# A kernel of three model blocks on one core: the first block's three output layers in Strassen's form, and a feed-forward tile's sums moved earlier on VectorE

### What is the reference?

```python
# first block, ahead of its mixture of 16 experts
g_a, g_b = jnp.split(jax.nn.sigmoid(gates + b_merge_gate[l]), 2, axis=-1)
merged = g_a * (y_a @ w_proj_a[l]) + g_b * (y_b @ w_proj_b[l])     # "pa", "pb"
x = x + g1 * (merged @ w_out[l])                                   # "wo"
h2 = modulate(rmsnorm(x, norm2_g[l]), sh2, sc2)
x = x + g2 * expert_choice_ffn(h2, w_router[l], w_exp_gate[l], w_exp_up[l], w_exp_down[l])

# second block, its end
f = rms_norm(h, ffn_norm_g[i]) @ w_ff1[i]                          # "ff1", 1024 to 4096
h = h + jnp.square(jax.nn.relu(f)) @ w_ff2[i]                      # "ff2", 4096 to 1024
```

### What does the change do?

The three output layers of the first block become seven-product stages as well. "pa" and "wo" compute their first pair as four plain block products, and the other three in seven; "pb" computes all four pairs in seven (`plain=False`). The gate, the join and the residual addition run on VectorE over a finished pair, two chunks at once, from an SBUF buffer. The class for seven products is made general: banks rotate over all eight, ScalarE copies product 4 out of its bank, and ScalarE alone evicts the plain pair. In "ff2", `sums(1)` is called after product 4 of the first tile, ahead of `third(1)`, and no longer after product 5 and behind `third(1)`. The first tile's products are taken in the order 1, 2, 7, 4, 6, 5, 3.

```diff
-    def joined(eng, ps, ch, t0, t1):
-        nc.vector.tensor_tensor(gb[:, ch, :], ps, gb[:, ch, :], ALU.mult).then_inc(core.dve_step.sem, core.dve_step.add(1))
-
-        nc.vector.wait_ge(core.dve_step.sem, core.dve_step.at(ch + 1))
-        return nc.vector.tensor_tensor(ga[:, ch, :], ga[:, ch, :], gb[:, ch, :], ALU.add)
     squares = S3[:, :, 0:SEQ]
-    stage = DenseStage(core, [
-        ("pa", units_of(lambda kk: u[:, kk, :], SEQ, lambda eng, ps, ch, t0, t1: nc.vector.tensor_tensor(ga[:, ch, :], ps, ga[:, ch, :], ALU.mult), "dve")),
-        ("pb", units_of(lambda kk: yb[:, kk, :], SEQ, joined, "dve")),
-        ("wo", units_of(lambda kk: ga[:, kk, :], SEQ, lambda eng, ps, ch, t0, t1: nc.vector.scalar_tensor_tensor(
-            out=x[:, ch, :], in0=ps, scalar=core.mod[:, 16 + ch, 0:1], in1=x[:, ch, :], op0=ALU.mult, op1=ALU.add), "dve",
-            ("act", lambda act, ch, t0, t1: nc.scalar.activation(squares[:, ch, :], x[:, ch, :], ACT.Square))))])
-    stage.after("wo", 0, "pb", 0)
-    stage.run()
+    raw = [core.work[:, 1024 * i:1024 * (i + 1)].rearrange("p (k t) -> p k t", k=2) for i in range(2)]
+    both = lambda t, p: t[:, 2 * p:2 * p + 2, :]
+    act_of = lambda t: lambda k, a, b: t[:, 4 * k:4 * k + 4, a:b]
+    step = Chain(nc.vector, core.dve_step)
+    to_raw = lambda p: raw[p % 2]
+
+    def gated(dve, p):
+        return nc.vector.tensor_tensor(both(ga, p), raw[p % 2], both(ga, p), ALU.mult)
+
+    def joined(dve, p):
+        step(nc.vector.tensor_tensor(raw[p % 2], raw[p % 2], both(gb, p), ALU.mult))
+        return nc.vector.tensor_tensor(both(ga, p), both(ga, p), raw[p % 2], ALU.add)
+
+    def added(dve, p):
+        for ch in (2 * p, 2 * p + 1):
+            ins = nc.vector.scalar_tensor_tensor(out=x[:, ch, :], in0=raw[p % 2][:, ch % 2, :], scalar=core.mod[:, 16 + ch, 0:1], in1=x[:, ch, :],
+                                                 op0=ALU.mult, op1=ALU.add)
+        return ins
+    pa = SevenProducts(core, "pa", act_of(u), SEQ, flat[1], Carve(flat[3]), to_raw, gated, "dve")
+    pb = SevenProducts(core, "pb", act_of(yb), SEQ, flat[4], Carve(flat[3][:, 1536:]), to_raw, joined, "dve", plain=False)
+    wo = SevenProducts(core, "wo", act_of(ga), SEQ, flat[1], Carve(flat[6]), to_raw, added, "dve",
+                       ready=lambda dve: pb.pair_done(dve, 3), x_ready=lambda pe, k: pb.pair_done(pe, k // 2),
+                       behind=lambda act, p: nc.scalar.activation(both(squares, p), both(x, p), ACT.Square))
+    SevenStage(core, [pa, pb, wo]).run()
...
-    up = SevenProducts(core, "ff1", H, T, S6, flat, lambda ch: hidden[:, ch, :], relu_squared)
+    normed_h = core.side[0]["chunk"]
+    up = SevenProducts(core, "ff1", lambda k, a, b: H[:, 4 * k:4 * k + 4, a:b], T, core.slab[6], flat, lambda p: hidden[:, 2 * p:2 * p + 2, :],
+                       relu_squared, ready=lambda dve: dve.wait_ge(normed_h.sem, normed_h.at(KC)))
...
+        uses, done = [], {}
+        for part in parts:
+            done = part.follow(done, uses, [core.bank[b] for b in banks])
...
+    READ = {4: "held", 1: "copied", 6: "u2", 7: "u3", 2: "out11", 5: "out22", 3: "out12"}
...
+    def follow(self, done, uses, banks):
+
+        self.base = {k: done.get(k, 0) for k in self.core.seven}
+        n = self.halves[0][1]
+        at = len(uses)
+        steps = [("plain", i) for i in range(4 * self.plain)] + [(p, which) for p in range(self.plain, self.count) for which in self.ORDER]
+        self.bank, self.free = {}, {}
+        for i, use in enumerate(steps):
+            self.bank[use] = banks[(at + i) % len(banks)][:, 0:n]
+            self.free[use] = uses[at + i - len(banks)] if at + i >= len(banks) else None
+            uses.append(("plain_read", self.base["plain_read"] + use[1] + 1) if use[0] == "plain" else
+                        (self.READ[use[1]], self.base[self.READ[use[1]]] + use[0] - self.plain + 1))
...
+        core, mm, h = self.core, self.core.nc.tensor.matmul, self.h
         T1, T2, T3, T4 = self.T
-        for p in range(1, self.count):
+
+        def free(use):
+            if self.free[use]:
+                name, n = self.free[use]
+                pe.wait_ge(core.seven[name].sem, core.seven[name].at(n))
+        if self.plain:
+            n, _, final, A = self.pairs[0]
+            core.weight_ready(pe, n)
+            for at, (i, j) in enumerate(((0, 0), (1, 0), (0, 1), (1, 1))):
+                free(("plain", at))
+                for k in range(2 * h):
+                    if at == 0:
+                        self.x_ready(pe, k)
+                        for b in before:
+                            b.ready(pe, k)
+                    last = mm(self.bank["plain", at], A[i][k // h][:, k % h, :], self.B[k // h][j][:, k % h, :], start=k == 0, stop=k == 2 * h - 1)
+                if final and at == 3:
+                    last.then_inc(core.weight_used.sem, 1)
+                else:
+                    self.done(last, "plain")
+                yield
+        for p in range(self.plain, self.count):
             n, first, final, A = self.pairs[p]
+            nth = p - self.plain + 1
             if first:
                 core.weight_ready(pe, n)
...
+            if nth == 1 and not self.sums_of:
+                self.after(pe, "sums", 1)
+            for at, which in enumerate(self.ORDER):
+                free((p, which))
+                if which in (6, 7, 5, 3):
+                    self.after(pe, {7: "third", 6: "second", 5: "first", 3: "fourth"}[which], nth)
+                a, b = {1: (A[0][0], self.B[0][0]), 2: (A[0][1], self.B[1][0]), 3: (A[0][1], self.B[1][1]), 4: (A[1][1], T4),
+                        5: (A[0][0], T1), 6: (A[1][1], T2), 7: (A[1][0], T3)}[which]
+                for k in range(h):
+                    last = mm(self.bank[p, which], a[:, k, :], b[:, k, :], start=k == 0, stop=k == h - 1)
+                if which == 3 and final:
+                    last.then_inc(core.weight_used.sem, 1)
+                else:
+                    self.done(last, "product")
+                if at in (1, 3, 5, 6):
+                    yield
+
+    def finish(self, engine, p):
+
+        if p < self.plain:
+            self.after(engine, "plain_read", 4)
+        else:
+            self.after(engine, "out12", p - self.plain + 1)
+        self.done(self.post(engine, p), "rows")
 
     def act(self, act):
+        core, nc = self.core, self.core.nc
+        if self.plain:
+            for at, (i, j) in enumerate(((0, 0), (1, 0), (0, 1), (1, 1))):
+                if self.pairs[0][2] and at == 3:
+                    act.wait_ge(core.weight_used.sem, self.pairs[0][0] + 1)
+                else:
+                    self.after(act, "plain", at + 1)
+                self.done(nc.scalar.copy(self.to(0, i, j), self.bank["plain", at]), "plain_read")
+                yield
+        for p in range(self.plain, self.count):
+            nth = p - self.plain + 1
+            self.product_done(act, p, 4)
+            if self.post and self.by == "dve" and p >= 2:
+                self.after(act, "rows", p - 1)
+            self.done(nc.scalar.copy(self.to(p, 1, 0), self.bank[p, 4]), "held")
...
+    def prepare(self, dve, p):
+
         n, first, _, A = self.pairs[p]
-        if first:
-            core.weight_ready(dve, n)
-        tt(A[1][0], A[0][0], A[1][0], ALU.subtract).then_inc(s["third"].sem, s["third"].add(1))
+        if first or p == self.plain:
+            self.core.weight_ready(dve, n)
+        self.done(self.core.nc.vector.tensor_tensor(A[1][0], A[0][0], A[1][0], ALU.subtract), "third")
 
     def dve(self, dve):
-        core, s, nc = self.core, self.core.seven, self.core.nc
+        core, nc = self.core, self.core.nc
         tt = nc.vector.tensor_tensor
...
+        step = Chain(dve, core.seven["step"])
         B, (T1, T2, T3, T4) = self.B, self.T
...
+        if not self.sums_of:
+            self.ready(dve)
+            tt(T3, B[1][1], B[0][1], ALU.subtract)
+            step(tt(T1, B[0][1], B[0][0], ALU.subtract))
+            step(tt(T2, B[1][1], T1, ALU.subtract))
+            self.done(tt(T4, B[1][0], T2, ALU.subtract), "sums")
+        if self.count > self.plain:
+            self.prepare(dve, self.plain)
+        for _ in range(4 * self.plain):
+            yield
+        for p in range(self.plain, self.count):
+            A, nth = self.pairs[p][3], p - self.plain + 1
             s1, u2, u3 = self.s1[p % 2], self.u2[p % 2], self.u3[p % 2]
+            bank = lambda which: self.bank[p, which]
             self.product_done(dve, p, 4)
-            after("third", p)
-            done(tt(A[1][1], A[1][1], A[1][0], ALU.subtract), "second")
+            self.after(dve, "third", nth)
+            self.done(tt(A[1][1], A[1][1], A[1][0], ALU.subtract), "second")
             self.product_done(dve, p, 1)
-            after("second", p)
-            done(tt(A[0][0], A[1][1], A[0][0], ALU.add), "first")
+            self.after(dve, "second", nth)
```

(45 more changed lines are left out.)

### What does the profiler show before the change?

The page is one execution under the profiler, slowest core; times in us unless marked ns, Lnnn a source line. Parts: engine busy times, 40 slices in busy tenths (PEclk is TensorE's granted clock), DMA queues, the critical chain, the costliest instruction groups (busy, mean ns, idle before and its releaser), DMA issues. The chain is left out here.

```text
span 3919.6 us, 52707 instructions
## 1 busy us (share of the span) xinstructions
PE 3605.5 (92%) x23520; PEld 2105.6 (54%) x23520; DVE 1004.7 (26%) x2232; ACT 636.7 (16%) x1383; POOL 77.4 (2%) x128
## 2 busy tenths in 40 slices
PE   7999999688898888889888899999999999999997
PEld 4444654433233333247677787888787444443464
DVE  1210431201111011123666313335523032101042
ACT  2111530100000000013343114112100001001231
POOL 0000000000000000000222000000000000000000
PEclk8999999799999999999999999999999999999999
DMA  5333001299999999960000210222222211120110
GB/s 225 115 138 119 23 22 64 81 429 427 428 421 427 425 427 427 426 253 22 3 4 4 82 54 23 76 79 86 86 74 77 70 69 55 65 86 32 49 62 22
DMA packets 121729, 593.56 MB, mean 151 GB/s; under 512 B 7296, under 2 KB 29440, under 8 KB 95136
## 3 DMA queue, kind: packets, MB, share of 16 engines
q1 hardware_dynamic: 121504, 590.20, 37.8%
HBM read 588.08 MB, written 2.10 MB: 151 GB/s over the span
## 5 line engine op out<-in xcount | busy, mean ns | idle before, releaser
L388 PE MATMUL banks<-slabs,ring 128*128 128x512 f32 (+2 forms) x3880 | 1345.4, 505 | 10.1 <-PEq L318 6.3
L388 PEld LDWEIGHTS banks<-slabs,ring 128*128 128x128 f32 x3880 | 733.0, 191 | 577.8 <-issue 515.1
L1813 PE MATMUL banks<-ring,slabs 128*64 128x512 f32 x3072 | 691.3, 598 | 121.1 <-DMA ring<-in_w_exp 108.8
L1813 PEld LDWEIGHTS banks<-ring,slabs 128*64 128x64 f32 x3072 | 219.8, 137 | 564.2 <-issue 427.3
L2367 PE MATMUL banks<-slabs,ring 128*128 128x264 f32 x840 | 187.1, 386 | 0.0
L2367 PEld LDWEIGHTS banks<-slabs,ring 128*128 128x128 f32 x840 | 159.6, 190 | 27.3
L2583 PE MATMUL banks<-slabs,ring 128*128 128x264 f32 x768 | 172.5, 386 | 1.5 <-DVE ring L2642 1.5
L2583 PEld LDWEIGHTS banks<-slabs,ring 128*128 128x128 f32 x768 | 145.8, 190 | 26.8 <-DVE ring L2642 1.9
L388 PE MATMUL banks<-ring,slabs 128*128 128x512 f32 (+3 forms) x560 | 158.3, 439 | 0.0
L1940 DVE TENSOR_TENSOR slabs<-slabs,banks 128x512 f32<-128x512 f32 x32 | 22.0, 688 | 512.0 <-PE banks L1813 512.0
L388 PEld LDWEIGHTS banks<-ring,slabs 128*128 128x128 f32 (+1 forms) x560 | 91.7, 188 | 70.0 <-issue 67.3
(11 more groups left out here) (490 smaller groups left out, 3235.7 us busy)
## 6 DMA issues: line engine op xcount, KB each, us to landing
ring<-in_w_exp SPq DMA_DIRECT2D x192, 2048.0 KB, 15.8
ring<-in_w_in SPq DMA_DIRECT2D x19, 2048.0 KB, 11.2
ring<-in_w_ff SPq DMA_DIRECT2D x16, 2048.0 KB, 8.2
ring<-in_even_w_in SPq DMA_DIRECT2D x14, 2048.0 KB, 7.8
ring<-in_w_ada SPq DMA_DIRECT2D x12, 2048.0 KB, 8.3
ring<-in_w_out SPq DMA_DIRECT2D x4, 2048.0 KB, 7.8
ring<-in_even_w_out SPq DMA_DIRECT2D x4, 2048.0 KB, 7.8
ring<-in_w_proj_a SPq DMA_DIRECT2D x2, 2048.0 KB, 7.9
```

The source lines that it names most:

```text
L388: mm = core.nc.tensor.matmul(to, lhsT, rhs, start=kk0 + k < g, stop=kk0 + k >= kcs - g)
L1813: ins = mm(out[64 * c:64 * c + CAP, :], lhsT[:, k, :], w[:, at:at + 512], start=first and k == 0, stop=last and k == 3)
```

### What were the times without the change?

| | |
|---|---|
| time, median of 3 runs (lowest to highest) | 3908.91 us (3908.18 to 3912.2) |
| the profiled execution's own time | 3921.38 us |
| its span in the profile | 3919.6 us |
| TensorE (PE) busy | 3605.5 us, 92% |
| VectorE (DVE) busy | 1004.7 us, 26% |
| ScalarE (ACT) busy | 636.7 us, 16% |
| granted clock of TensorE, mean | 0.975 of 2.4 GHz |
| HBM read | 588.08 MB, 151 GB/s over the span |

### What happened to the run time?

About level: a run takes 0.34% less time than it did.

The changed kernel takes 3899.35 us (median of 12 runs, 3891.17 to 3903.34) beside 3912.03 us for the kernel before in the same comparison. The ratio is 0.9966 with a 95% interval of 0.9958 to 0.9975, or 13.3 us less (9.8 to 16.4). The prediction was 3895 us with a range of 3889 to 3902, from a forecast gain of 13.8 us. The forecast was counted down from 3908.91 us, the median of three runs; the twelve runs beside the changed kernel have theirs at 3912.03, so most of the 4.4 us between 3895 and 3899.35 lies in the starting point and not in the gain.

The account below looks back on a forecast made before the run. TensorE was taken to bound both places. A net 4.5 us in the first block (16.3 - 6.7 - 3 - 0.5 - 1.6) plus 9.3 in "ff2" gave 13.8 us, counted down from 3908.91 to 3895 us, range 3889 to 3902.

Parts of the forecast that it names:

- Fewer columns for TensorE: First block's output layers: pairs of 56 records take 12.1 us in place of 13.7; ten pairs save 16.5, plain pairs return 0.2.
- VectorE has room inside a layer: First block's output layers: VectorE has about 8 us of work per 12.1 us pair, so it should not hold TensorE.
- The stall ahead of the second layer: Ahead of "pb", which has no plain pair, TensorE waits for an eviction, a gate and four sums: 6.7 us lost.
- The low clock behind that stall: After the wait ahead of "pb", records at a lowered clock cost about 3 us more, judged from 14 slow "ff2" records.
- The tail: At the end of "wo", the last output layer, the tail grows by 1.6 us.
- net gain in the first block: The three output layers: 16.3 us saved less 6.7, 3, 0.5 and 1.6 leaves 4.5 us gained.
- The feed-forward sums: In "ff2", earlier sums shrink the 7.4 us wait to about 1.2 and remove the slow records: 9.3 us gained.
- The experts' wait for DMA: Experts behind the first block wait for DMA, but their stream shifts with TensorE, so the gain passes through.
- The way to no gain that was named: Stall ahead of "pb" and short waits hold the clock low through much of it: some 15 us, leaving 3910; same 0.08.

### Why the prediction came out right, and which of its terms were off

The time of 3899 us lies in the range of 3889 to 3902, and the gain of 13.3 us (9.8 to 16.4) agrees with the 13.8 forecast. Two separate causes make it. The larger is the earlier start of the second feed-forward tile's activation sums on VectorE, which had stood behind a wait that they did not need: with that move alone made in the old kernel it gained 10.6 us (5.5 to 15.2), and in the traces the first two tiles took 32.2 to 32.3 us in place of 41.5. The smaller is the seven-product form of the three output layers of the first block: with the sums put back where they were, it gained 4.3 us (0.8 to 7.4).

- **Fewer columns for TensorE: right.** The forecast was 12.1 us for a pair of output chunks in place of 13.7, scaled from the feed-forward layer's 0.222 us for 264 columns. It measured 12.1 us with no gap inside a layer. Plain records of 512 columns followed each other every 0.429 us and those of 256 every 0.216, so a plain pair in halved width cost 0.1 to 0.15 us more (13.81 and 13.88 us in place of 13.73; 0.1 was forecast). The Trainium skill's page "TensorE: Matmul & The Clock Gate", section "Wait — 56ns, not 53.3ns?", gives start-to-start as N divided by 2.4 GHz plus some 2.5 ns. With N taken as twice the columns for these float32 records, the trace agrees at both widths: the sum is 0.216 us for 256 columns and 0.429 for 512.
- **VectorE has room inside a layer: right.** Some 8 us of 12.1 were forecast. It was busy 7.7 us of 12.1 in the pairs of the second layer and about 6.5 in those of the first, and TensorE did not wait for it there.
- **The stall ahead of the second layer: right in size.** That layer has no plain pair during which VectorE could make its four activation sums. 6.7 us were forecast from a 0.4 us eviction, a 1.2 us gate and four sums of 1.2 us, which add up to 6.4 (6.5 with the unrounded times), so 0.2 us of the forecast had no term; TensorE waited 6.61 us. At the start of the third layer it waited 0.44 us where 0.5 was forecast. The Trainium skill's page "VectorE: DVE Perf Modes", section "The TRN2 errata — SBUF-src ops pay a fixed extra latency per instruction", gives (N + 151) / 0.96 ns for a float32 tensor_tensor, 1.22 us for 1024 elements, and the trace shows 1.22.
- **The low clock behind that stall: oversized.** The forecast took 3 us from the slow records behind the 7.4 us wait in the feed-forward stage. Here the layer's 224 records took 49.92 us in one execution and 50.53 in another, where 48.35 are due at the pace of the first layer's pairs: 1.6 and 2.2 us. In a run in which this layer, too, had a plain first pair, this removed stall and slow records together, and the three layers fell from 161.1 to 154.5 us. The step that failed was to carry the cost over from the other stage. In the first 3.5 us behind either wait, read in the execution with the sums put back, the granted clock was 0.50, the 1.2 GHz level, but the amount of slow work differed from execution to execution: the 14 records behind the unchanged 7.42 us wait took 6.19, 5.44, 5.98 and 6.25 us in four executions.
- **The tail: right in size, incomplete in effect.** The last layer's closing work on VectorE and ScalarE, ahead of the norm, was forecast to grow by 1.6 us. The wait ahead of the norm grew from 1.75 to 3.29 us, by 1.5. Not foreseen, and put at nothing in the sum, was that this longer wait lets the clock fall ahead of the norm's short bursts: over its first 16 records the granted clock was 1.00 before and 0.77 after. The unchanged stretch from the norm to the experts took 68.0 us in both executions with the plain form and 69.1 to 71.8 with the seven products. With the plain form and only a longer wait, made by more squares on ScalarE (2.8 and 3.8 us), it took 71.8 and 70.5 us, one execution each and on another chip. So the tail costs 1 to 3.8 us on top of its 1.5.
- **Two misses of opposite sign.** 4.5 us were forecast as net gain in the first block, with nothing lost behind it. In the traces of the whole change and of the seven products alone, the layers themselves gave 5.7 and 5.1, more than forecast, chiefly since the slow records cost less. The stretch behind took 3.8 and 1.0 of it back, so 1.9 and 4.05 us were left at the first expert product. That the timed 4.3 us lie so near the 4.5 is in part luck. At the end of the experts it was 3.7 and 4.8, since the experts were 1.7 and 0.8 us shorter in these executions, with no change to their code.
- **The feed-forward sums: right.** The sums were to start when the first tile's last weight sum ends and to leave a short wait. The wait fell from 7.42 to 1.04 us (1.2 forecast, for sums ending at 2826.7; 2816.9 and 9.6 are 2826.5, which gives 1.0) and the 14 records behind it from 6.19 to 3.35 us; 9.3 us were forecast and the trace shows 9.1. VectorE had sat idle for 5.1 us between the first tile's weight sums and the next step, waiting for a product that the sums did not need.
- **The experts' wait for DMA does not absorb the gain: borne out.** With a plain first pair in the second layer as well, the layers were 6.6 us shorter than in the whole change, and 5.8 us of it were left at the end of the experts, which read HBM at 422 GB/s in the kernel before and 423 after. Their own length varied between 947.3 and 950.7 us in seven executions with no change to their code.

The way to no gain that was named, a clock held low through much of the second layer, did not happen: only the first product or so behind the stall ran slow.

What stays open: how large the net of the seven products is between 0.8 and 7.4 us, and whether the whole kernel keeps the 6.6 us that the plain first pair saved. It measured 16.4 us under the kernel before (11.3 to 21.1) where the whole change measured 13.3 (9.8 to 16.4), and these intervals overlap.

### What carries over to other kernels?

When a multiplication is traded for sums (seven block products in place of eight), the saving inside the layer is easily computed and arrives in full, but the seams decide the net: here 16.4 us of saved matmul time (ten pairs at 12.09 us in place of 13.73) became 4.3 in the timed runs, chiefly through a 6.6 us wait for sums that nothing covered. Give each layer something to compute while its sums are made, such as one plain pair: that took 6.6 us off the three layers in the trace. And look for work that stands in an engine's program behind a wait it doesn't need: moving four sums ahead of one such wait gained 10.6 us, where the new form of three layers gained 4.3.

### What did the runs show of the hardware?

TensorE's clock can fall in a short wait between two stages, and the stage behind pays for it. The same 16 matmul records of the norm behind the output layers, with the wait ahead of them and the granted clock over them (1.00 is 2.4 GHz, 0.50 is 1.2):

| wait | 16 records | mean granted clock | to the first expert product |
|---|---|---|---|
| 1.75 and 1.74 us, two executions | 1.92 us | 1.00 | 68.0 us |
| 2.79 us | 2.52 us | 0.74 | 71.8 us |
| 3.29 us | 1.92 us | 1.00 | 69.1 us |
| 3.29 us | 2.44 us | 0.77 | 71.8 us |
| 3.29 us | 2.82 us | 0.66 | 71.5 us |
| 3.82 us | 3.45 us | 0.55 | 70.5 us |

The cost varies from execution to execution for the same wait, and the whole stretch does not follow its first 16 records. The Trainium skill's page "TensorE: Matmul & The Clock Gate", section "What's actually happening", says that the number of slow matmuls at a kernel's start is run-variable; the three rows for 3.29 us show the same behind a wait inside a kernel.
